# Value products of attention with V as the stationary operand, two kinds of head in the two column halves of the array

### What does this kernel compute?

```python
def diff_block(q0, q1, kv_end):
    s = einsum('bqhmd,bkhmd->bmhqk', q[:, q0:q1], k[:, :kv_end]) * scale + bias   # ALiBi and chunk mask
    p = softmax(s, axis=-1)
    p_diff = p[:, 0] - lam * p[:, 1]
    return einsum('bhqk,bkhd->bqhd', p_diff, v[:, :kv_end])        # head dim of v: 64

def mla_block(q0, q1, kv_end):
    s = einsum('bqhd,bkhd->bhqk', q[:, q0:q1], k[:, :kv_end]) * scale
    p = softmax(where(allowed, s, -inf), axis=-1)
    return einsum('bhqk,bkhd->bqhd', p, v[:, :kv_end])             # head dim of v: 64
```

### Which lines change?

V becomes the stationary operand of the value products, 64 columns wide, and the turned map moves (128 columns). The diff head's product is written to PSUM partitions 0 to 63, the MLA head's to 64 to 127, and the two are issued in turn. The two units of a step now have the same query tile. Outputs come with the head dimension on the partitions, so ScalarE copies the two banks of a pair of heads to SBUF (`copy_o`), TensorE turns them back in eight transposes (`turn_o`), and `o_out` reads those from PSUM. `turn_p` and `p_out` go by steps (both kinds), diff maps rotate through three pairs of buffers and MLA maps through two. The banks of the diff and the MLA output are swapped between the halves, so that the two kinds write different banks. The copy `oT` shares its memory with the second norm's gains, which are loaded later. The semaphore `l_b2` is merged with another.

```diff
-DIFF_TILES = [7, 0, 6, 1, 5, 2, 4, 3]
-MLA_TILES = [0, 7, 1, 6, 2, 5, 3, 4]
-UNITS = [unit for p in range(DH) for d, m in zip(DIFF_TILES, MLA_TILES) for unit in ((0, p, d), (1, p, m))]
+TILES = [7, 0, 6, 1, 5, 2, 4, 3]
+UNITS = [(kind, p, i) for p in range(DH) for i in TILES for kind in range(2)]
...
+    for v in range(NV):
+        if v > T and v % T == 1:
+            order += [("o", 2 * (v // T) - 2 + half) for half in range(2)]
+        order += [("p", 2 * CHUNKS_BEFORE[v] + k) for k in range(2 * len(chunks_of(2 * v)))]
+        after.append(len(order))
+    order += [("o", 2 * DH - 2 + half) for half in range(2)]
...
+def map_at(u, m):
+
+    return 6 + u // 2 % 2 if UNITS[u][0] else 2 * (u // 2 % 3) + m
...
-                def p_out(u):
-
-                    for c, (lo, hi) in enumerate(chunks_of(u)):
-                        r = CHUNKS_BEFORE[u] + c
-                        act.wait_ge(pe_t, r + 1)
-                        if r >= 4:
-                            act.wait_ge(pe_v, r - 3)
-                        n = (hi - lo) * P
-                        A(PT[r % 4][:, 0:n], bank(4 + r % 2, 0, n), ACT.Copy).then_inc(a_pt, 1)
+                def p_out(v):
+
+                    for c, (lo, hi) in enumerate(chunks_of(2 * v)):
+                        for kind in range(2):
+                            r = 2 * (CHUNKS_BEFORE[v] + c) + kind
+                            act.wait_ge(pe_t, TURN["p", r] + 1)
+                            if r >= 4:
+                                act.wait_ge(pe_v, r // 2 - 1)
+                            n = (hi - lo) * P
+                            A(PT[r % 4][:, 0:n], bank(4 + TURN["p", r] % 2, 0, n), ACT.Copy).then_inc(a_pt, 1)
+
+                def copy_o(p):
+
+                    act.wait_ge(pe_v, CHUNKS_BEFORE[T * (p + 1)])
+                    if p >= 1:
+                        act.wait_ge(pe_t, TURN["o", 2 * p - 1] + 1)
+                    A(oT, PS[:, 6 * 512:8 * 512], ACT.Copy).then_inc(a_oc, 1)
...
-                    p_out(u)
+                    if u % 2:
+                        if u % PAIR == 1 and u > 1:
+                            copy_o(u // PAIR - 1)
+                        p_out(u // 2)
...
-                        if u >= NPM:
-                            dve.wait_ge(pe_t, CHUNKS_BEFORE[u - AHEAD])
+                        if u // 2 >= 3 - kind:
+                            dve.wait_ge(pe_t, TURNED[u // 2 - 3 + kind])
...
-                    V.tensor_tensor(O[:, :, o:o + 64], bank(6 + kind).rearrange("p (t d) -> p t d", t=T),
-                                    spread(rinv[:, 2 * kind + p % 2, :, 0], 2, [P, T, 64]), ALU.mult).then_inc(dv_o, 1)
+                    for kind in range(2):
+                        o, lo = 64 * (p + DH * kind), 4 * (half ^ kind)
+                        ins = V.tensor_tensor(O[:, lo:lo + 4, o:o + 64],
+                                              bank(4 + n % 2).rearrange("p (t d) -> p t d", t=4)[:, :, 64 * kind:64 * kind + 64],
+                                              spread(rinv[:, 2 * kind + p % 2, lo:lo + 4, 0], 2, [P, 4, 64]), ALU.mult)
+                    ins.then_inc(dv_o, 1)
...
+                def turn_p(v):
+
+                    for c, (lo, hi) in enumerate(chunks_of(2 * v)):
+                        for kind in range(2):
+                            if c == 0 and kind == 0:
+                                pe.wait_ge(dv_comb, v + 1)
+                            elif c == 0:
+                                pe.wait_ge(a_exp, MAPS_BEFORE[2 * v + 2])
+                            b = turned(TURN["p", 2 * (CHUNKS_BEFORE[v] + c) + kind])
+                            for k in range(lo, hi):
+                                ins = TR(bank(b, (k - lo) * P, (k - lo) * P + P),
+                                         Pm[map_at(2 * v + kind, 0)][:, k * P:k * P + P], ident)
+                            ins.then_inc(pe_t, 1)
+
+                def turn_o(p):
+
+                    for half in range(2):
+                        b = turned(TURN["o", 2 * p + half])
+                        for k in range(4):
+                            o = (4 * half + k) * P
+                            ins = TR(bank(b, k * P, k * P + P), oT[:, o:o + P], ident)
+                        ins.then_inc(pe_t, 1)
...
-                        for k in range(lo, hi):
-                            v = Vm[:, k, n, :] if kind else Vd[:, k, n * DVD:(n + 1) * DVD]
-                            ins = MM(bank(6 + kind, 64 * i, 64 * i + 64), PT[r % 4][:, (k - lo) * P:(k - lo) * P + P],
-                                     v, start=(k == 0), stop=(k == i))
+                            q = (k - lo) * P
+                            MM(bank(6 + i // 4, o, o + P, parts=64), Vd[:, k, p * DVD:(p + 1) * DVD],
+                               PT[r % 4][:, q:q + P], start=(k == 0), stop=(k == i))
+                            ins = MM(PS[64:128, (7 - i // 4) * 512 + o:(7 - i // 4) * 512 + o + P], Vm[:, k, p, :],
+                                     PT[(r + 1) % 4][:, q:q + P], start=(k == 0), stop=(k == i))
                         ins.then_inc(pe_v, 1)
...
-                    if u >= 2:
-                        pv(u - 2)
-                    turn_p(u)
-                pv(NU - 2)
-                pv(NU - 1)
+                    if u % 2:
+                        v = u // 2
+                        if v >= 1:
+                            pv(v - 1)
+                        if v > T and v % T == 1:
+                            turn_o(v // T - 1)
+                        turn_p(v)
+                pv(NV - 1)
+                pe.wait_ge(a_oc, DH)
+                turn_o(DH - 1)
```

More of the change, by code:

```diff
@@ L100, with number_turns @@
 NYG = 4
-NPM = AHEAD + 1
+NV = NU // 2
 MAPS_BEFORE = [sum(maps_of(v) for v in range(u)) for u in range(NU + 1)]
-DIFFS_BEFORE = [sum(1 - UNITS[v][0] for v in range(u)) for u in range(NU + 1)]
-CHUNKS_BEFORE = [sum(len(chunks_of(v)) for v in range(u)) for u in range(NU + 1)]
+CHUNKS_BEFORE = [sum(len(chunks_of(2 * w)) for w in range(v)) for v in range(NV + 1)]
+def number_turns():
+    order, after = [], []
+    for v in range(NV):
[4 more added lines that the diff above has]
+    order += [("o", 2 * DH - 2 + half) for half in range(2)]
+    return order, {k: n for n, k in enumerate(order)}, after
+TURNS, TURN, TURNED = number_turns()
+def map_at(u, m):
+    return 6 + u // 2 % 2 if UNITS[u][0] else 2 * (u // 2 % 3) + m
 def number_projections():
@@ L314, in build @@
         dist, mask = new(SEQ), new(SEQ)
-        g2row = at(top[0], D)
+        g2row, oT = at(top[0], D), at(top[0], 2 * 512)
         tabq, tabk = new(T, 2, MR), new(T, 2, MR)
@@ L326, in build @@
         pm_at = [RE + 4 * KB * k for k in range(5)] + [60 * KB, 56 * KB, top[0] - 2 * MH * MQK]
-        Pm = [[at(pm_at[2 * k + m], SEQ) for m in range(2)] for k in range(NPM)]
+        Pm = [at(pm_at[k], SEQ) for k in range(8)]
         wr = new(KC, G + E)
@@ L338, in build @@
         krs = new(T)
-        mxs, sums, rat, rinv = new(2 * NPM), new(2 * NPM), new(NPM), new(4, T, 2)
+        mxs, sums, rat, rinv = new(8), new(8), new(4), new(4, T, 2)
         qss, qrs, xss, xrs, gy = new(6), new(6), new(2), new(2), new(6)
@@ L424, in build @@
         a_v, a_vm = sem("values_out"), sem("latent_values_out")
-        l_u, l_conv, l_sig, l_gp, l_dec, l_exp, l_b2, l_sr, l_y, l_y2, l_ms, l_fin = (
-            sem(n) for n in ("lru_in", "lru_conv", "lru_gates", "gelu_poly", "lru_decay", "lru_exp", "lru_b2",
+        l_u, l_conv, l_sig, l_gp, l_dec, l_exp, l_sr, l_y, l_y2, l_ms, l_fin = (
+            sem(n) for n in ("lru_in", "lru_conv", "lru_gates", "gelu_poly", "lru_decay_then_b2", "lru_exp",
                              "lru_root", "lru_y", "lru_y_squared", "lru_rms", "lru_done"))
@@ L433, in build @@
         pe_s, pe_t, pe_v = sem("scores"), sem("turned"), sem("pv")
-        dv_pass, a_exp, dv_comb, a_pt = (sem(n) for n in ("biased", "exped", "combined", "p_out"))
+        dv_pass, a_exp, dv_comb, a_pt, a_oc = (sem(n) for n in ("biased", "exped", "combined", "p_out", "o_copied"))
         a_q, dv_qs, pl_q, dv_qu, dv_qr = (
@@ L572, in _ @@
                 sp.wait_ge(pe_s, MAPS_BEFORE[PAIR * (DH - 1)])
-                src = a["rows"][bass.ds(l, 1), R_G2:R_G2 + KC, :].rearrange("o r p -> o (r p)")
-                sp.dma_start(g2row, src.to_broadcast([P, D])).then_inc(s_wr, 16)
                 for k in range(KC):
@@ L585, in _ @@
                     sp.dma_start(xr[i % 2], xrd[tile(i), :]).then_inc(s_xr[i % 2], 16)
+                    if i == 1:
+                        sp.wait_ge(pe_t, len(TURNS))
+                        src = a["rows"][bass.ds(l, 1), R_G2:R_G2 + KC, :].rearrange("o r p -> o (r p)")
+                        sp.dma_start(g2row, src.to_broadcast([P, D])).then_inc(s_wr, 16)
                     if i >= 1:
@@ L837, in _ @@
                 v_out(2)
-                act.wait_ge(l_b2, 1)
+                act.wait_ge(l_dec, 3)
```

(88 more changed lines are left out.)

### What does the profiler show before the change?

One profiled execution on the slowest core, in us unless ns is written; L12 is line 12 of the kernel. 1 busy time (PEld: TensorE's weight loads), 2 busy tenths in 40 slices (PEclk: granted clock), 3 DMA queues, 4 the chain that ended last, 5 costly groups with the idle time before them and its releaser, 6 DMA issues.

```text
span 2128.2 us, 28189 instructions
## 1 busy us (share of the span) xinstructions
PE 1990.9 (94%) x9446; PEld 1423.2 (67%) x9446; DVE 1273.7 (60%) x2509; ACT 1029.1 (48%) x1926; POOL 443.1 (21%) x382
## 2 busy tenths in 40 slices
PE   7999999999999999999489999899999999999991
PEld 4555657888787677676245555588887877776760
DVE  2244377888665766666342454678886558666663
ACT  3023257878411566666220232678883116666650
POOL 1242140000001234332123411400000012333310
PEclk9999999999999999999789999999999999999996
DMA  7020121122134999998740202112131259999977
GB/s 278 30 89 28 67 60 30 31 61 90 52 117 154 379 347 357 361 365 302 269 155 30 89 27 91 36 31 50 41 109 60 99 216 374 348 362 369 361 259 297
DMA packets 118315, 365.74 MB, mean 172 GB/s; under 512 B 19146, under 2 KB 27956, under 8 KB 118196
## 3 DMA queue, kind: packets, MB, share of 16 engines
q1 hardware_dynamic: 98612, 326.45, 43.4%
q0 software_dynamic: 18432, 33.60, 4.2%
q10 hardware_dynamic: 1152, 4.19, 0.5%
HBM read 322.23 MB, written 75.50 MB: 187 GB/s over the span
## 4 chain that ended last, share of the span: by engine, by line
PE 80%; DVE 8%; issue 4%; DMA 3%; ACT 3%; POOL 2%; PEldq 1%; SPq 0%; another core or an unknown queue 0%; ACTq 0%; POOLq 0%; DVEq 0%
PE PS L2064 15%; PE PS L1753 14%; PE PS L2085 9%; PE PS L2018 8%; PE PS L1910 7%; PE PS L1884 7%; PE PS L1727 5%; PE PS L1897 4%; PE PS L2049 2%; DMA mem<-in_exp_w 2%; DVE mem L1329 1%; POOL mem L654 1%; PE PS L1964 1%; PE PS L1719 1%; PE PS L1840 1%
## 5 line engine op out<-in xcount | busy, mean ns | idle before, releaser
L1592 DVE TENSOR_TENSOR w_up_low<-mem,w_up_high 128x2048 fp32r<-128x2048 f32 x128 | 287.8, 2289 | 199.8 <-ACT w_up_high L990 199.6
L1753 PE MATMUL PS<-mem 128*128 128x384 f32 (+1 forms) x1024 | 331.0, 479 | 0.0
L652 POOL TENSOR_SCALAR mem<-mem 128x1 f32<-128x1 f32 (+4 forms) x122 | 52.6, 431 | 1116.1 <-DVE mem L1364 391.2
L1753 PEld LDWEIGHTS PS<-mem 128*128 128x128 f32 x1024 | 191.4, 190 | 120.3 <-issue 2.6
L910 ACT ACTIVATE mem<-mem 128x1024 f32<-128x1024 f32 (+7 forms) x288 | 221.1, 770 | 80.2 <-DVE mem L1329 79.8
L990 ACT ACTIVATE w_up_high<-mem 128x2048 fp32r<-128x2048 f32 x128 | 237.5, 1906 | 32.4 <-DMA mem<-in_exp_w 32.1
L1329 DVE CUSTOM_DVE_ANT_0 mem<-PS,mem 128x1024 f32<-128x1024 f32 (+7 forms) x288 | 210.6, 755 | 65.9 <-PE PS L1884 63.1
L2085 PE MATMUL PS<-mem 128*128 128x512 f32 x512 | 232.1, 596 | 2.8 <-ACT mem L1009 2.8
L1910 PEld LDWEIGHTS PS<-mem 128*128 128x128 f32 x1728 | 216.8, 192 | 21.8 <-issue 10.6
L2064 PE MATMUL PS<-w_up_high,rows_high 128*128 128x512 f32 x512 | 222.7, 435 | 1.6 <-DVE rows_low L1600 1.6
L1910 PE MATMUL PS<-mem 128*128 128x64 f32 x1728 | 215.4, 270 | 0.0
(11 more groups left out here) (269 smaller groups left out, 3147.8 us busy)
## 6 DMA issues: line engine op xcount, KB each, us to landing
mem<-in_exp_w SPq DMA_DIRECT2D x192, 1024.0 KB, 14.9
mem<-y_rows SPq DMA_DIRECT2D x32, 512.0 KB, 7.0
mem<-in_w_in SPq DMA_DIRECT2D x6, 1536.0 KB, 7.0
k_stack<-qk_parts SPq DMA_DIRECT2D x36, 256.0 KB, 4.4
q_stack<-qk_parts SPq DMA_DIRECT2D x36, 256.0 KB, 6.4
out<-mem SPq DMA_DIRECT2D x2, 4096.0 KB, 14.9
mem<-in_w_out SPq DMA_DIRECT2D x16, 512.0 KB, 8.2
mem<-out SPq DMA_DIRECT2D x16, 512.0 KB, 4.2
```

The source lines that it names most:

```text
L1592: V.tensor_tensor(w_up_lo[b % 4][c].bitcast(F32R), w_up[b % 4][c], w_up_hi[b % 2][c], ALU.subtract).then_inc(m_wl, 1)
L1753: ins = MM(bank(b, 0, n), xnT[:, k, tile(i)], w_in_sb[g % 2][:, k, 0:n], start=(k == 0), stop=(k == KC - 1))
```

### How long did it take before?

| | before |
|---|---|
| time, median of 3 runs | 2125.64 us (2124.79 to 2132.59) |
| the profiled execution's own time | 2130.4 us |
| its span in the profile | 2128.2 us |
| TensorE busy (matmul) | 1990.9 us, 94% |
| VectorE busy | 1273.7 us, 60% |
| ScalarE busy | 1029.1 us, 48% |
| `pv`'s line L1910 in the chain that ended last | 7% of the span |
| scores' line L1884 / turns' line L1897 in that chain | 7% / 4% |

### What was predicted before the run?

TensorE bounds attention before, the other engines after: 191 us plus 15 idle makes 206 per layer, plus 2.5 at its end. That saves 13.5 us per layer, 27 in both, giving 2098 us, range 2064 to 2142.

### Faster or slower?

Slower: a run takes 8.6% more time than it did.

The change makes the kernel slower: 2311.94 us (2308.73 to 2314.09, 4 runs) against 2129.11 us for the kernel before beside it, a ratio of 1.0858 with a 95% interval of 1.0828 to 1.0889. That is 183 us more, where the prediction had 27 us less.

The account below looks back on a forecast made before the run.

Parts of the forecast that it names:

- TensorE sets the pace before: Attention stage, about 222 us per layer: TensorE busy 49.8 of every 50 us, VectorE and ScalarE about 41.3.
- products in the two column halves run side by side: Value products: a pair of records takes 108 ns instead of 240, about 57 us less per layer.
- the coarser order costs 15 us of idle time per layer: Attention stage: three score maps through two PSUM slots and largest tiles meeting in one step, priced at 15 us idle.
- TensorE's need falls to 175 us per layer: Attention stage: TensorE's need falls from 222 to about 175 us, with 7 us of added transposes.
- 57 were expected: Value products: about 57 us per layer go if the column halves run side by side.
- the next engine would set the stage, at 191 us: Attention stage: other engines need 184 us per layer, and ScalarE gains 7 us of copies, so 191.
- The strongest way to a slower kernel: Value products: halves run in turn, 10 us saved is spent, coarser order costs 7 per layer: 2140 us; slower over 0.5%: 0.24.
- Equal tiles in one step: Attention steps: both heads' largest tiles meet in one step, priced with the score maps at 15 us idle per layer.

### Why was the prediction wrong?

The kernel became 183 us slower because the change turned and copied the attention maps once per step of two units instead of once per unit, as the kernel before does. The proof is the kernel that keeps everything else of the change, V stationary in the two column halves, the equal tiles, the paired products and the turning back, and only turns and copies each unit by itself: it took 2139.3 us, 1.006 of the kernel before, where the change took 1.0858. It has six buffers for turned chunks where the change has four, which the finer order needs. With the change no copy is listed as waiting for a buffer, so the buffers are unlikely to be the cause, but no run separates them from the order.

- **That TensorE sets the pace before** was right: it is idle for 4.9 us of the first layer's 226.5 us. (The prediction took this stage as 222 us long, ending at 545 us; its last value product ends at 549.3 us.)
- **That products in the two column halves run side by side** was right. Their records start 0.01 us apart, and a pair takes 0.11 us instead of 0.24. The Trainium skill's page "TensorEngine Tiling (Array Packing)", section "Tiling Modes", says that different tiles can load and multiply in parallel; by that rule, the trace agrees. With the steps left as they are and V moving again the kernel took 205 us more than the kernel before, not 183, so the swap is worth about 22 us inside the steps, by one run.
- **That the coarser order costs 15 us of idle time per layer** is the step that failed. It was a price without a row under it, and it was put on the score maps and the large tiles alone; the wait of turned chunks for copies was not in it. The first layer's stage with turns and copies per step is 318.2 us long, with turns and copies per unit 233.0 us: 85 us per layer, nearly six times as much.
- **How the order costs that.** A unit has at most two chunks of turned tiles, and there are two banks. Per unit, a chunk waits for copies of the unit before. Per step, large tiles have four chunks, so the third waits for the copy of the first in the same step, and ScalarE makes that copy only after the exponentials of the diff unit scored ahead. Those exponentials wait for VectorE, VectorE for scores, and the next scores stand behind the turns. With nothing changed but the copies put ahead of those exponentials, the kernel took 2207.2 us, 105 us less than with the change (one run), and the turns' wait for copies fell from 39.6 to 11.3 us in the first layer.
- **That TensorE's need falls to 175 us per layer** missed too. Even in the kernel that turns and copies per unit TensorE is busy for 204.8 us of the first layer's stage, where it was 221.6 before. The products gave nearly what was forecast: their records are busy for 59.1 us instead of 107.7, 49 us less where 57 were expected. The rest was lost around them. The turning back takes 5.5 us, and turns and scores are busy for 7 us more. Before the change, the groups' busy times add up to 48 us more than TensorE's own, because the end of one group is covered by the start of the next; in the finer order they add up to only 29 us more. No run isolates why.
- **That the next engine would set the stage, at 191 us**, failed as well. ScalarE's 197.9 us and VectorE's 186.1 us of work are near what was forecast, but the stage is 318.2 us long, and with turns and copies per unit it is still 233.0 us, with ScalarE busy for 188.9. Busy time is a lower bound of a stage, and a stage comes near it only where each engine has work queued while it waits for another.
- **What the prediction left out was the clock.** Over the first stage TensorE idles for 75 of 318 us and its granted clock is 0.87; product pairs start 0.21 us apart in some stretches and 0.11 in others, the two levels of 1.2 and 2.4 GHz. The loss begins without it: between 350 and 400 us the clock is 1.00, and TensorE runs 283 records where it ran 373 before. Three kernels with the same 1,624 records in the stage show how much the clock adds. TensorE is busy for 243.2 us with the change, at 0.87; for 218.5 us with the copies put ahead of the exponentials, at 0.96; and for 204.8 us with turns and copies per unit, also at 0.96. So of the 85 us, 47 are idle time, about 25 go with the lower clock, and about 14 are longer busy time at the same clock, which no run explains. When idle matmuls were put into the waits instead, the clock rose to 0.93 and the kernel took 2297.7 us, 14 us less (one run); that points to a cost of the clock by itself, but not to its full size.
- **The strongest way to a slower kernel** was named as halves that run one after another, with 2140 us. The direction was right; the reason did not occur, and the coarser order was in it with 7 us per layer.
- **Equal tiles in one step** are nearly harmless: the kernel before with nothing else changed took 2140.5 us against 2135.1 us, one run each.
- **Why nothing is gained even with turns per unit.** TensorE is busy 204.8 us instead of 221.6 us in the first layer, but idle 28.2 us instead of 4.9 us, and the stage is 6.5 us longer than before. VectorE's 187 us and ScalarE's 189 us leave TensorE little to gain, and what it saves turns into waiting. The Trainium skill, "TensorEngine Tiling (Array Packing)", section "Performance Considerations", says that tiling speeds up TensorE but not the emptying of PSUM. By that rule, the trace agrees: in this kernel turns still wait 16.5 us for ScalarE's copies out of PSUM, and scores 4.9 us for VectorE's passes over it. What the best order would gain with the swap was not tried.

Putting the products between the scores, on top of the earlier copies, lowered the wait of the scores for VectorE from 31.2 to 8.5 us and the time by only 13 us, to 2193.8 us: other waits took its place, and the clock fell from 0.96 to 0.92 although TensorE idled for 36.3 us instead of 48.5. So the copies behind the exponentials are one shown part of the loss. The remaining 54 us, down to the 2139.3 us of the finer order, were not split further.

### What carries over to other kernels?

Before engines are given work in larger groups, count the buffers between them: a group that fills all of its banks by itself has to wait for its own reader, and the reader's place in its own order (here two exponentials) becomes part of the chain. When three engines are each 80% busy or more, a saving on the slowest is worth about the gap to the next at most, and a coarser order can cost more than that: here the gap was 35 us per layer (221.6 less 187.0 us of busy time), and the order cost 85. Keep the old grain and swap the operands alone first. A TensorE that begins to idle can lose its clock as well, so that a wait costs more than its own length: here about 25 us on top of 47.

### What did the hardware show beyond that?

The step between narrow and full loads isn't free. Inside a burst of products at full clock the pairs start 0.11 us apart, but the first turn after it starts 0.21 us after the last pair (457.54 to 457.75 us), and in the kernel that turns per unit it is the same. In the kernel before, where both loads are full, it took about 0.10 us: the last record of the burst below, about 0.27 us long, starts near 444.54 us, and the turn at 444.64 us.

```profile
442.91 1.90 PE L1910 MATMUL PS<-mem 128*128 128x64 f32 x16
444.64 0.28 PE L1897 MATMUL PS<-mem 128*128 128x128 f32 x1
```

At the other end, the first pair of a burst is followed by the second after 0.15 us:

```profile
456.06 0.32 PE L1964 MATMUL PS<-mem 128*64 128x128 f32 x1
...
456.21 0.27 PE L1964 MATMUL PS<-mem 128*64 128x128 f32 x1
...
456.33 0.27 PE L1964 MATMUL PS<-mem 128*64 128x128 f32 x1
```

Together that is about 0.14 us per burst, and with 48 bursts per layer an estimate of 7 us, which no run isolated. The Trainium skill, "TensorEngine Tiling (Array Packing)", section "Tiling Modes", says that changing the tiling mode drains TensorE. By that rule, the trace agrees in the 0.10 us that the gap grew by; that a drain is the reason was not tested.
